# Attention layer with RWKV and experts: rwkv columns moved between the attention units, four output column groups, w_ada by rows

### What does this kernel compute?

```python
mod = jax.nn.silu(c) @ w_ada + b_ada            # 9 rows, 1024 x 6144
sh1, sc1, gt1, sh2, sc2, gt2 = jnp.split(mod[:, None, :], 6, axis=-1)
h = rms_norm(x, norm1_g) * (1.0 + sc1) + sh1
proj = h @ w_in                                 # 1024 x (1536 + 1792)
q, k, v = jnp.split(proj[..., :3 * ATTN_WIDTH], 3, axis=-1)
q, k = rope(rms_norm(q, q_norm_g), pos), rope(rms_norm(k, k_norm_g), pos)
attn = dilated_attention(q, k_all, v_all, k_past.shape[1])   # softmax(q k^T / 8 + log count) v
rw, shift_new, wkv_new = rwkv7_group(proj[..., 3 * ATTN_WIDTH:], shift0, wkv0, ...)
x = x + gt1 * (jnp.concatenate([attn, rw], axis=-1) @ w_out)
x = x + gt2 * moe_ffn(rms_norm(x, norm2_g) * (1.0 + sc2) + sh2, ...)
```

### What was edited?

- Modulation: w_ada comes in 8 slabs of 128 whole rows (3 MB each, four in the ring). Each slab gives its share of all 12 column chunks, which stay in three banks, at four output column groups (partitions 0, 32, 64, 96), and one addition of the bias follows after the last slab. x is loaded after the fourth slab. Bias and gains are laid out to match.
- Projection: only q, k and v. The transposes of q and k run between the units of v. The RWKV columns are left to attention.
- Attention: 28 groups (14 blocks x 2 halves of the tokens) of 8 products follow the units' work, one in each of the steps 0 to 27, through one bank that ScalarE empties. Scores use two banks instead of three. The sample tokens' probabilities are divided by their sums inside the loop, the values come through four buffers, and their products go to four column groups, one for each gathered group. The attention output is collected elsewhere and copied to its place at the end. The zero rows (16 x 512 KB) are all written after the fourth sample token's values were issued.
- RWKV: transposes and stores the rows of the token shift at its start.

```diff
     NC = NB + 1
-    NCH = 6 * D // 512
+    SLAB = 6 * D
+    SLABS = NSLOT * SLOT // SLAB
+    COLS, GROUPS = 4, SLAB // 512 // 4
     with ExitStack() as ctx:
         sem = m.sem
...
             sp.dma_start(c_rows[NB:NC, :], io["c_prompt"]).then_inc(c_in, 16)
-            for n in range(NCH):
-                if n >= NSLOT:
-                    sp.wait_ge(chunk_mm, n - NSLOT + 1)
-                sp.dma_start(slot_view(m.wring, n), wide(io["w_ada"][0], n * 512)).then_inc(ada_in[n % NSLOT], 16)
-
-            for t in range(NT):
-                sp.dma_start(m.h[:, t, :], io["x_prompt"][0, t * P:(t + 1) * P, :]).then_inc(m.x_in[t], 16)
-            sp.dma_start(m.h[0:NB, NT, :], io["x_sample"][:, 0, :]).then_inc(m.x_in[NT], 16)
+            for k in range(KT):
+                if k >= SLABS:
+                    sp.wait_ge(slab_mm, k - SLABS + 1)
+                sp.dma_start(slab(k), io["w_ada"][0, k * P:(k + 1) * P, :]).then_inc(ada_in[k % SLABS], 16)
+                if k == SLABS - 1:
+                    for t in range(NT):
+                        sp.dma_start(m.h[:, t, :], io["x_prompt"][0, t * P:(t + 1) * P, :]).then_inc(m.x_in[t], 16)
+                    sp.dma_start(m.h[0:NB, NT, :], io["x_sample"][:, 0, :]).then_inc(m.x_in[NT], 16)
             for j in range(WIN_AHEAD):
-                sp.wait_ge(chunk_mm, NCH - NSLOT + j + 1)
+                sp.wait_ge(slab_mm, SLABS + ((j + 1) * SLOT - 1) // SLAB + 1)
                 sp.dma_start(slot_view(m.wring, j), wide(io["w_in"][0], j * 512)).then_inc(m.win_in[j], 16)
             sp.wait_ge(mod_scaled, 1)
-            sp.dma_start(m.mod_dram, mod).then_inc(mod_out, 16)
-            sp.wait_ge(mod_out, 16)
+            for j in range(COLS):
+                sp.dma_start(m.mod_dram.rearrange("r (g j n) -> r j g n", j=COLS, n=512)[:, j], mod[32 * j:32 * j + NC])\
+                    .then_inc(mod_out, 16)
+            sp.wait_ge(mod_out, 16 * COLS)
 
         @block.scalar
...
-            for n in range(NCH):
-                dve.wait_ge(chunk_mm, n + 1)
-                nc.vector.tensor_add(mod[:, n * 512:(n + 1) * 512], m.bank[n % 2][0:NC, :],
-                                     bias[:, n * 512:(n + 1) * 512]).then_inc(chunk_added, 1)
...
             dve.wait_ge(mean_done, 1)
             nc.vector.reciprocal(rstd, rstd).then_inc(ms_done, 1)
+            dve.wait_ge(bias_in, 16 * 8)
+            dve.wait_ge(slab_mm, KT)
+            nc.vector.tensor_add(mod, m.psum[:, 0:GROUPS * 512].rearrange("p (g n) -> p g n", g=GROUPS), bias).then_inc(added, 1)
+            dve.wait_ge(added, 1)
+            for i, (grp, rows) in enumerate(((0, slice(64, P)), (2, slice(0, 64)))):
+                v = mod[rows, grp, :]
+                last = nc.vector.scalar_tensor_tensor(v, v, 1.0, gains[rows, i, :], ALU.add, ALU.mult)
+            last.then_inc(mod_scaled, 1)
...
-                for k in range(KT):
-                    last = nc.tensor.matmul(m.bank[n % 2][0:NC, :], ct[:, k, :], w[:, k, :],
-                                            start=(k == 0), stop=(k == KT - 1))
-                last.then_inc(chunk_mm, 1)
+            pe.wait_ge(banks_zero, 1)
+            for k in range(KT):
+                pe.wait_ge(ada_in[k % SLABS], 16 * (k // SLABS + 1))
+                for g in range(GROUPS):
+                    for j in range(COLS):
+                        n = COLS * g + j
+                        last = nc.tensor.matmul(m.bank[g][32 * j:32 * j + NC, :], ct[:, k, :], slab(k)[:, n * 512:(n + 1) * 512],
+                                                start=(k == 0), stop=(k == KT - 1))
+                last.then_inc(slab_mm, 1)
 
...
-            for f in range(RF):
-                act.wait_ge(rwkv_mm, f + 1)
-                nc.scalar.copy(m.pp[:, f, 1:1 + TOK // 2], m.bank[f % 2][:, 0:TOK // 2])
-                nc.scalar.copy(m.pp[:, f, 1 + TOK // 2:], m.bank[2 + f % 2][:, 0:TOK // 2]).then_inc(rwkv_copied, 1)
-            for u in range(2 * NT):
-                n, t = u // NT, u % NT
-                act.wait_ge(qkt_psum, u + 1)
-                nc.scalar.copy((m.kt if n else m.qt)[:, :, cols_of(t)],
-                               m.bank[4 + u % 4][:, :].rearrange("p (k c) -> p k c", k=4)).then_inc(qkt_copied, 1)
+                elif t < NT:
+                    for v in (2 * t, 2 * t + 1):
+                        act.wait_ge(qkt_psum, v + 1)
+                        nc.scalar.copy((m.kt if v % 2 else m.qt)[:, :, cols_of(t)],
+                                       m.bank[v % 4][:, :].rearrange("p (k c) -> p k c", k=4)).then_inc(qkt_copied, 1)
...
-            for f in range(RF):
-                j = 3 + f // 4
-                pe.wait_ge(win_in[j], 16)
-                if f >= 2:
-                    pe.wait_ge(rwkv_copied, f - 1)
-                w = slot_view(m.wring, j, 512 if j < 6 else 256)
-                for out, cols in ((m.bank[f % 2], slice(0, TOK // 2)), (m.bank[2 + f % 2], slice(TOK // 2, TOK))):
-                    for k in range(KT):
-                        last = nc.tensor.matmul(out[:, 0:TOK // 2], w[:, k, (f % 4) * P:(f % 4 + 1) * P], m.ht[:, k, cols],
-                                                start=(k == 0), stop=(k == KT - 1))
-                last.then_inc(rwkv_mm, 1)
-            for u in range(2 * NT):
-                n, t = u // NT, u % NT
-                pe.wait_ge(roped, n * (NT + 1) + t + 1)
-                if u >= 4:
-                    pe.wait_ge(qkt_copied, u - 3)
-                else:
-                    pe.wait_ge(proj_copied, 3 * (NT + 1))
-                for j in range(4):
-                    last = nc.tensor.transpose(m.bank[4 + u % 4][:, j * P:(j + 1) * P],
-                                               qk[:, n, t, j * P:(j + 1) * P], m.ident[:, :])
-                last.then_inc(qkt_psum, 1)
-            pe.wait_ge(rwkv_copied, RF)
-            for f in range(RF):
-                last = nc.tensor.transpose(m.bank[f // 4][0:NB + 1, (f % 4) * P:(f % 4 + 1) * P],
-                                           m.pp[:, f, SEQ:SEQ + NB + 1], m.ident[:, :])
-            last.then_inc(shift_psum, 1)
+                if n == 2 and t < NT:
+                    for v in (2 * t, 2 * t + 1):
+                        pe.wait_ge(roped, v % 2 * (NT + 1) + t + 1)
+                        if v >= 4:
+                            pe.wait_ge(qkt_copied, v - 3)
+                        for j in range(4):
+                            last = nc.tensor.transpose(m.bank[v % 4][:, j * P:(j + 1) * P],
+                                                       qk[:, v % 2, t, j * P:(j + 1) * P], m.ident[:, :])
+                        last.then_inc(qkt_psum, 1)
...
+            sp.wait_ge(pad_set, 1)
+
+            def cache_rows(cache, new, dst, b, landed):
+                past = cache[0, b].rearrange("t h d -> t (h d)")
+                for g, (win, d) in enumerate(PATTERNS):
+                    sp.dma_start(dst[:, g, :], past[PAST - win:PAST:d, :]).then_inc(landed, 16)
+                sp.dma_start(dst[0:1, 3, :], new[b:b + 1, :]).then_inc(landed, 16)
+
+            for b in range(2):
+                cache_rows(io["cache_k"], m.qk_new[:, 1, :], kg[:, b], b, kg_in[b])
+            for b in range(2):
+                cache_rows(io["cache_v"], m.v_new, vg[:, b], b, vg_in[b])
+            for b in range(2, NB):
+                sp.wait_ge(scored, b - 1)
+                cache_rows(io["cache_k"], m.qk_new[:, 1, :], kg[:, b % 2], b, kg_in[b % 2])
+            for b in range(2, NB):
+                if b < 4:
+                    sp.wait_ge(scored, NB - 3 + b)
+                else:
+                    sp.wait_ge(sample_pv, b - 3)
+                cache_rows(io["cache_v"], m.v_new, vg[:, b % 4], b, vg_in[b % 4])
+                if b == 3:
+                    sp.wait_ge(zero_set, 1)
+                    for j in range(EXPERTS, BLOCKS):
                         sp.dma_start(m.y_dram[j * BLK:(j + 1) * BLK, :], zero_rows).then_inc(rows_zero, 16)
+            sp.wait_ge(m.out_v, 16 * (NT + 1))
             sp.wait_ge(rows_zero, 16 * MORE)
...
+                if s < GROUPS:
+                    rwkv_columns(s)
+                if s == 3 * NB + 6:
+                    act.wait_ge(centred, 1)
+                    nc.scalar.activation(sc, sc, ACT.Exp, scale=SCALE).then_inc(sample_exp, 1)
+            act.wait_ge(ct_copied, U)
+            nc.scalar.copy(m.ct[:, 0:2, 0:SEQ], ct[:, 0:2, 0:SEQ])
...
+            def sample_normalise():
+                dve.wait_ge(sums_mm, 1)
+                nc.vector.tensor_reduce(rsum.rearrange("p (b h) -> p b h", b=NB),
+                                        m.bank[7][:, 0:NB * G * NH].rearrange("p (b g h) -> p b h g", b=NB, g=G),
+                                        AXX, ALU.add).then_inc(summed, 1)
+                dve.wait_ge(summed, 1)
+                nc.vector.reciprocal(rsum, rsum).then_inc(sums_inv, 1)
+                dve.wait_ge(sums_inv, 1)
```

(151 more changed lines are left out.)

96 lines of the change are left out of this document (37 added, 59 removed).

### Where does the old version spend its time?

One profiled execution on the slowest core, in us unless ns is written; L12 is line 12 of the kernel. 1 busy time (PEld: TensorE's weight loads), 2 busy tenths in 40 slices (PEclk: granted clock), 3 DMA queues, 4 the chain that ended last, 5 costly groups with the idle time before them and its releaser, 6 DMA issues. The chain is left out here.

```text
span 2163.9 us, 27735 instructions
## 1 busy us (share of the span) xinstructions
PE 1902.6 (88%) x10286; PEld 1349.6 (62%) x10286; DVE 1493.8 (69%) x1344; ACT 1021.1 (47%) x880; POOL 159.2 (7%) x164
## 2 busy tenths in 40 slices
PE   7879998997659778199999999999999999999970
PEld 1133685543349534178787878787878787878760
DVE  0156004744577534179999999999999999999954
ACT  0111002221233123067777777777777777777741
POOL 0000000000050010401000000000000000000005
PEclk9979996567669889589999999999999999999985
DMA  9750003413010051779999999999999999999826
GB/s 348 254 181 25 35 1 104 146 38 129 5 40 5 5 179 59 248 280 372 382 366 385 367 382 367 383 367 381 370 380 370 382 367 380 370 382 371 339 108 237
DMA packets 127865, 535.02 MB, mean 247 GB/s; under 512 B 15031, under 2 KB 16963, under 8 KB 94728
## 3 DMA queue, kind: packets, MB, share of 16 engines
q1 hardware_dynamic: 113122, 490.81, 59.0%
q0 software_dynamic: 7680, 25.31, 3.2%
q10 hardware_dynamic: 7000, 18.01, 2.1%
HBM read 498.16 MB, written 35.89 MB: 247 GB/s over the span
## 5 line engine op out<-in xcount | busy, mean ns | idle before, releaser
L1867 DVE TENSOR_TENSOR ex_weights_lo<-weight_ring,ex_weights_hi 128x2048 fp32r<-128x2048 f32 x256 | 574.2, 2285 | 19.5 <-ACT ex_weights_hi L1802 17.9
L1802 ACT CAST ex_weights_hi<-weight_ring 128x2048 fp32r<-128x2048 f32 x256 | 486.4, 1913 | 151.4 <-PE banks L1975 91.6
L1954 PE MATMUL banks<-ex_weights_hi,ex_rows_hi_lo 128*128 128x512 f32 x2048 | 515.8, 394 | 1.4 <-ACT ex_weights_hi L1802 1.4
L1954 PEld LDWEIGHTS banks<-ex_weights_hi,ex_rows_hi_lo 128*128 128x128 f32 x2048 | 381.5, 189 | 92.5 <-issue 12.7
L1872 DVE TENSOR_TENSOR ex_weights_lo<-weight_ring,ex_weights_hi 128x2048 fp32r<-128x2048 f32 x128 | 293.2, 2294 | 53.2 <-ACT ex_weights_hi L1809 53.2
L1809 ACT CAST ex_weights_hi<-weight_ring 128x2048 fp32r<-128x2048 f32 x128 | 244.7, 1914 | 101.3 <-PE banks L1954 101.3
L1954 PE MATMUL banks<-ex_weights_lo,ex_rows_hi_lo 128*128 128x512 f32 x1024 | 275.6, 391 | 0.0
L1975 PE MATMUL banks<-ex_weights_hi,ex_rows_hi_lo 128*128 128x512 f32 x1024 | 259.2, 395 | 2.6 <-ACT ex_weights_hi L1809 2.6
L1975 PEld LDWEIGHTS banks<-ex_weights_hi,ex_rows_hi_lo 128*128 128x128 f32 x1024 | 191.1, 189 | 55.1 <-issue 13.2
L1954 PEld LDWEIGHTS banks<-ex_weights_lo,ex_rows_hi_lo 128*128 128x128 f32 x1024 | 193.3, 189 | 40.4
L1975 PE MATMUL banks<-ex_weights_lo,ex_rows_hi_lo 128*128 128x512 f32 x512 | 137.7, 391 | 0.0
(11 more groups left out here) (321 smaller groups left out, 1900.2 us busy)
## 6 DMA issues: line engine op xcount, KB each, us to landing
weight_ring<-in_moe_w_gu SPq DMA_DIRECT2D x256, 1024.0 KB, 8.5
weight_ring<-in_moe_w_down SPq DMA_DIRECT2D x128, 1024.0 KB, 9.8
weight_ring<-in_w_ada SPq DMA_DIRECT2D x12, 2048.0 KB, 19.4
expert_rows<-ex_plain ACTq DMA_DIRECT2D x32, 512.0 KB
weight_ring<-in_w_in SPq DMA_DIRECT2D x6, 2048.0 KB, 17.9
expert_rows<-weight_ring SPq DMA_DIRECT2D x16, 512.0 KB
weight_ring<-in_cache_k SPq DMA_DIRECT2D x24, 256.0 KB, 3.2
weight_ring<-in_cache_v SPq DMA_DIRECT2D x24, 256.0 KB, 3.4
```

Source lines behind the costliest of these rows:

```text
L1802: nc.scalar.copy(hi_of(i), raw_chunk(m, i)).then_inc(q["gu_hi"], 1)
L1867: V.tensor_sub(lo_of(i), raw_chunk(m, i), plain(hi_of(i))).then_inc(q["gu_lo"], 1)
L1954: last = T.matmul(m.bank[n], x[:, i, :], w[:, n * 512:(n + 1) * 512], start=False, stop=(i == GU - 1 and w is lo))
```

### What were the times without the change?

| | |
|---|---|
| median of 3 runs | 2162.22 us (2161.94 to 2167.48) |
| profiled execution | 2165.72 us, span 2163.9 us |
| TensorE busy | 1902.6 us (88%) |
| TensorE weight load busy | 1349.6 us (62%) |
| VectorE busy | 1493.8 us (69%) |
| ScalarE busy | 1021.1 us (47%) |
| mean granted TensorE clock | 0.898 |
| HBM | 498.16 MB read, 35.89 MB written |

### What was predicted before the run?

Until the experts start, TensorE was taken to limit nearly every stage, so changes there move the end one for one. Terms -17 - 102 + 39 - 18 + 3 = -95 us gave 2068 us, 8 times in 10 within 2040 to 2106.

### Faster or slower?

Faster: a run takes 4.5% less time than it did.

The changed kernel takes 2066.83 us (median of 4 runs, 2062.95 to 2068.87) against 2162.43 us before (4 runs): ratio 0.9549, 95% interval 0.9534 to 0.9564. The forecast was 2068 us. The profiled execution has a span of 2063.1 us at a mean granted clock of 0.916 (before: 2163.9 us at 0.898).

What follows compares the result with a forecast made beforehand.

Steps and rivals of the forecast that it cites:

- Modulation: First stage: overlapping small products leave the transfers at 387 GB/s; ends near 81 us instead of 100, in all -17 us.
- Projection: The rwkv columns (98 us) leave, and so does a shift tail of some 4 us: -102 us.
- Clock or waits: Attention loop: dense matmuls in the first 28 steps raise TensorE's clock from 0.50 to 1.00.
- The size of the loop: Attention loop: some 58 us own work, 98 columns, about 9 waits; 165 us instead of 126, +39 us.
- The own products: Attention loop: its own TensorE work halves from about 115 to some 58 us as the clock rises to 1.00.
- The 2 us set aside for w_in transfers: First stage: about 2 us of its gain goes back to w_in transfers ahead of the modulation rows.
- Sample products with v: Sample PV: overlapped column groups and four value buffers leave cache rows as the bound; 40 us become about 22, -18 us.
- The stage behind: Stage after attention: the shift transposes and copies move there, +3 us.
- The sum: Whole kernel: -17 - 102 + 39 - 18 + 3 = -95 us, predicted time 2068 us.
- The strongest way to end slower: Interleaved loop stays at clock 0.50: 7 us per column group, loop over 310 us, kernel about 2210; slower given 0.04.

### Why was the prediction right?

**The outcome.** The change makes the kernel 4.5% faster (ratio 0.9549), 95.6 us in the medians and 100.8 us in the profiled pair. The main cause is that the 28 groups of RWKV columns, moved from a block of their own to between the attention units, keep TensorE's clock at 1.00 in a loop that ran at 0.50 before. Block and loop took 98 + 129 = 227 us before, and the interleaved loop takes 176.5, which is 50 us less. Put back as a block ahead of the loop, with all else as changed, they cost 54 us (2120.5 us): the loop alone took 126.1 us at 0.52, and with the 99 us block 225 us. The other two causes are products that overlap on four column groups: an estimated 17 of the 21 us gained in modulation, and 17 of the 20 us gained in the sample products with v. The end of projection is shorter by about 9 us too, since q and k are now transposed between the units of v and the shift rows later; no run took that part alone.

**Clock or waits.** The prediction took the clock to rise from 0.50 to 1.00 in the interleaved loop, because it read 1.00 in dense stretches. That was right, and it is shown rather than argued: with the columns in a block and 49 us of useless products between the units instead, the loop took 125.6 us at 1.00, against 126.1 us at 0.52 without them. Filling waits could not have paid for that, since the loop before leaves only 129 - 122 = 7 us in which TensorE stood idle. That the loop starts right behind a dense block does not help: with the block ahead, TensorE stood idle for 1.9 us early in the loop, and 8 us into it the clock was 0.50.

**The size of the loop.** Forecast 165 us, measured 176.5. The forecast was 98 us of columns, 58 of the loop's own products and 9 of waits. The columns were right (98.4 us as a block) and the waits were 3 us. The own products were the mis-sized term. The prediction let their time halve with the doubled clock, and TensorE was busy for 173.5 us in the loop, which leaves them 75 us, against 122.2 before. The kernel with useless products between the units gives 74 by the same subtraction. Single pairs of instructions show why: from the loop at the low clock to the loop at 1.00, the scores of a 512 wide unit went from 2.07 to 1.12 us, but a pair of 128x128 transposes only from 0.69 to 0.44 us. Part of a small product's time did not follow the clock. Since the loop before was also 3 us longer than read, the stage's difference was missed by 9 us, the largest error of the five.

**Projection.** Forecast -102 us, measured -106.7. The columns were 98 us as read. The forecast took 4 us off for what follows them, and that was too little: from the last column copy at 336.4 us to the next stage at 346.4 us there were 10 us of transposes, copies, stores and barrier, where the changed kernel needs 1.3 us after its last copy ends (217.5 to 218.8). The changed kernel's projection is also the shortest among profiles with the same code, which go up to 133.8 us against its 130.5.

**Modulation.** Forecast -17 us, measured -20.9. The mechanism held: the transfers set the end, the last slab landed at 74.1 us and its products took 4.4 us. The prediction took the rate of the kernel before, 387 GB/s, and stretches of 429 GB/s were measured. The 2 us set aside for w_in transfers ahead of the modulation rows were hardly needed: store to next stage took 6.5 us against 6.0 before. What made it possible is mostly the overlap: with each product waiting for the one before, the stage grew by 41 us and its gain was gone; about 24 of the 41 us are the added waits themselves. With three products in a row to each column group a slab took twice as long at the same clock, an estimate from 5.35 us at 1.00 against 5.31 us at 0.50. The stage grew by 2.0 us only, since the slabs come 7.3 us apart.

**Sample products with v.** Forecast -18 us, measured -19.8, and that it came so close was luck. The prediction said that the transfers of the cache rows would bound the part at 22 us. In front of the products with v only 0.2 us of waiting for a transfer shows. TensorE bounds it, with 1.0 us of products with v and 1.05 us of small ones per token at clock 1.00, and about twice that at its end, where the clock was 0.50 (408.5 to 415.2 us). On one column group it took 37.1 us and the kernel 18 us more.

**The stage behind.** Forecast +3 us for the transposes and copies of the shift rows; measured -0.9 us for all that follows, so they cost nothing that shows; what hid them was not looked into.

**The sum.** The five errors (-4, -5, +9, -2, -4) partly cancel and leave -6. The profiled pair has these 6 us: it differs by 101 us where 95 were forecast. The medians differ by 95.6 us, because the profiled run before was 3.3 us above its median and the one after 1.8 below. That 2068 came within 1.2 us of 2066.83 is therefore luck in part; the sum was better than its terms.

**The strongest way to end slower** was a clock that stays at 0.50 in the interleaved loop. It did not happen at full group size, nor at half of it.

### What carries over to other kernels?

Read the granted clock of a stage before its busy share. Here a loop that was 95% busy at 0.50 had 47 of its 122 us of products to give, and independent dense products that had to be done anyway, put between its small ones, brought them out. Do not count on a full half, though: the small products gave back less than that. Small products (9 or 32 output rows) should go to different column groups, and alternate between them: four products took 1.07 us that way and 3.60 us on one group. Their results then lie in partitions 0, 32, 64 and 96, and what reads them must be laid out for it. A wait after every product undoes this, and it cost 0.25 us each here. And look at what bounds the stage: where transfers did, the order of the products and the low clock hardly showed.

### What did the runs show of the hardware?

- A loop stayed at clock 0.50 for 129 us although TensorE's record reads 95% busy (122.2 of 128.8 us); 49 us more work in it (the loop behind a block of columns, with useless products between the units) brought 1.00 at no cost in the loop's time, 125.6 us against 126.1.
- Small f32 products gain less than half from the doubled clock. The loop's own products took 122 us at 0.50 and about 75 at 1.00; a pair of 128x128 transposes took 0.69 and 0.44 us, a pair of 64x512 products 2.07 and 1.12 us.
- Products to different column groups overlap even where three to the same group stand in a row: 24 instructions in 5.35 us at clock 1.00, against 10.3 us one after another. When the groups alternate they took 5.31 us at clock 0.50.
- A low clock cost nothing where overlapped products waited for transfers. The clock averaged 0.76 over modulation (0 to 76 us) in the changed kernel, whose slabs arrive 7.3 us apart and took at most 5.3 us each, and 1.00 in the kernel with serial products, whose modulation was the longer one by 41 us.
